# Second MLP of a two-layer decoder: u put together by VectorE, the norm's shift added in the last chunk, all low parts of the chunks on VectorE

### What does this kernel compute?

```python
h = layer_norm(DEEPNORM_ALPHA * h + (1 + g_m) * y, ln_g[2 * layer], ln_b[2 * layer])
u = modulate(h, sh_f, sc_f)                       # h * (1 + sc_f) + sh_f
y = jnp.square(jax.nn.relu(u @ mlp_w_up[layer])) @ mlp_w_down[layer]     # width 1024 -> 4096 -> 1024
h = layer_norm(DEEPNORM_ALPHA * h + (1 + g_f) * y, ln_g[2 * layer + 1], ln_b[2 * layer + 1])
```

### What does the change do?

1. GpSimd's work at the beginning of the second MLP goes: putting u together is now VectorE's (`raw_part`, one quarter each in downward steps 0, 1, 3 and 6), and `resid` is only multiplied by the gain row there, all eight tiles by VectorE (`scaled_turned`), one in each upward step.
2. The shift row is added in the last chunk. It is loaded anew after that chunk's first product, scaled by ScalarE and added by GpSimd to tiles 0 to 3 during the upward half, by VectorE to tiles 4 to 7 during the downward half. The rows of the last norm go to another place (`h_blocks[:, 4:6]`) and are loaded earlier.
3. The low parts of P6, P5 and P3's downward weights are made by VectorE in each chunk (`down_low`), at three places among its additions.
4. The sums of u keep their low parts in other temporary places (`sum_parts`): P7's stays where the ring has its place, so it isn't loaded back for chunk 1; P4 and P5 share one pair of places, so P5's high part waits for the store of P4's. The order is P7, P4, P6, P5 instead of P7, P6, P4, P5, and the weight rows of the first chunk of seven are all loaded at once.
5. Small shifts in the order of a chunk: VectorE's `up_add(5, 0)` stands before the low part of P3, ScalarE makes the high parts of P5 and P3 before the second of two squares, and in the last chunk VectorE's and ScalarE's parts of the downward weights are spread otherwise.

```diff
-            pool.wait_ge(rows_ready, 3)
-            for t in range(T // 2, T):
-                pool.wait_ge(tr_done, 2 * (TR_LN2 + t) + 2)
-                step.mark(pool.tensor_tensor(resid[:, t, 0:D], resid[:, t, 0:D], lnrows[:, 0, :], ALU.mult))
+            first = both_start(FIRST["mlp1"], CHUNKS - 1)
+            pool.wait_ge(group_done, first + 2)
+            pool.dma_start(lnrows[:, 1, :], consts["ln_b"][2].partition_broadcast(P)).then_inc(rows_in, 16)
+            pool.wait_ge(rows_ready, 4)
+            pool.wait_ge(dve_evac, DVE_BEFORE[first])
+            for t in range(T // 2):
                 pool.tensor_tensor(resid[:, t, 0:D], resid[:, t, 0:D], lnrows[:, 1, :], ALU.add).then_inc(h_by_pool, 1)
-            pool.wait_ge(lo_stored, 48)
-            for n, (k, t) in enumerate(((0, 0), (1, 0), (0, 1), (1, 1))):
-                pool.wait_ge(group_done, FIRST["mlp1"] + (6 if n < 2 else 8))
-                pool.tensor_tensor(quarter(u_whole, k, t), fr(quarter(uhi, k, t)), fr(quarter(ulo, k, t)),
-                                   ALU.add).then_inc(raw_again, 1)
-            with pool.Fori(0, len(SEVEN)) as i:
-                for product in DOWNS[4:]:
...
-                    pool.tensor_tensor(place_r(D_LO[product]), place(D_LO[product]), fr(place_r(D_HI[product])),
-                                       ALU.subtract).then_inc(w_low_by_pool, 1)
...
+            def raw_part(where):
+                v.wait_ge(lo_stored, 48)
+                v.tensor_tensor(quarter(u_whole, *where), fr(quarter(uhi, *where)), fr(quarter(ulo, *where)),
+                                ALU.add).then_inc(raw_again, 1)
...
                 if d == 11:
-                    v.wait_ge(sum_lo_stored[2], 16)
                     first_up_sum(0, 0)
                     third_up_sum(0, 0)
                 if d == 12:
+                    u_sum_low(3)
+                if d == 13:
+                    both_up_low("P7", 0, 0)
+                if d == 14:
+                    v.wait_ge(sum_lo_stored[2], 32)
                     second_up_sum(0, 0)
-                if d == 13:
+                if d == 15:
                     fourth_up_sum(0, 0)
...
+            def scaled_turned(t):
+                v.wait_ge(tr_done, 2 * (TR_LN2 + t) + 2)
+                v.wait_ge(rows_ready, 3)
+                v.tensor_tensor(resid[:, t, 0:D], resid[:, t, 0:D], lnrows[:, 0, :], ALU.mult).then_inc(h_written, 1)
...
+                    landed = sum_lo_stored[n - 1] if n else ring_in[0]
+                    sp.dma_start(dst[:, h * size:(h + 1) * size, :], fr(low)).then_inc(landed, 16)
...
+                up_add(5, 0, H22)
                 both_up_low("P3", q, i)
                 inner_low("P1", H11)
-                up_add(5, 0, H22)
+                up_add(5, 1, H22)
                 inner_low("P2", H12)
-                up_add(5, 1, H22)
...
                 add("P7", 3)
+                down_low("P6")
...
-                add("P6", 0, 1, 2)
+                add("P6", 0)
+                down_low("P5")
+                add("P6", 1, 2)
                 inner_low("P3", H12)
                 add("P6", 3)
-                add("P5", 0, 1)
+                add("P5", 0)
+                down_low("P3")
+                add("P5", 1)
...
+                if t < T // 2:
+                    v.wait_ge(h_by_pool, t + 1)
+                else:
+                    v.wait_ge(h_written, 3 * T + t + 1 - T // 2)
                 dst = resid[:, t, nh * HALF:(nh + 1) * HALF]
                 v.tensor_tensor(dst, ps[:, g % RING, :], dst, ALU.add).then_inc(dve_evac, 1)
+                if nh == 0 and t < T // 2:
+                    whole = resid[:, T // 2 + t, 0:D]
+                    v.wait_ge(rows_ready, 4)
+                    v.tensor_tensor(whole, whole, lnrows[:, 1, :], ALU.add).then_inc(h_written, 1)
```

More of the change, by code:

```diff
@@ L511, in build @@
         u_sum_lo = sem("u_sum_lo")
-        sum_lo_stored = [sem(f"sum_lo_stored{n}") for n in range(4)]
+        sum_lo_stored = [sem(f"sum_lo_stored{n}") for n in range(1, 4)]
         u_hi_whole = sem("u_hi_whole")
@@ L635, in ring_slot, with sum_parts @@
             return hlo[:, 2 * n - 2:2 * n, :].rearrange("p a (k n) -> p (a k) n", k=2)
[L637 to L643, removed]
+        SUM_PLACES = (("P7", (0, 1)), ("P4", (1, 0)), ("P6", (1, 1)), ("P5", (0, 0)))
+        def sum_parts(n):
+            product, where = SUM_PLACES[n]
+            raw, own = quarter(u_whole, *where), quarter(ulo, *where)
+            if product == "P7":
+                return [(raw, quarter(uhi, *where), own)]
+            temps = [stage[:, h, :].bitcast(F32R).rearrange("p (f n) -> p f n", f=2) if product == "P6" else
+                     place_r((AS2, AS4)[h]) for h in range(2)]
+            return [(raw[:, 2 * h:2 * h + 2, :], temps[h], temps[h]) for h in range(2)]
         def up_bank(first, product, f):
@@ L710, in _, with store_sum @@
             sp.wait_ge(group_done, FIRST["mlp1"] + 8)
-            up_row("a11", 0, 0)
-            up_row("a12", 0, 0)
-            for n, (product, where, tmp) in enumerate(SUM_PLACES):
+            for name in CHUNK_ROWS[4:]:
+                up_row(name, 0, 0)
+            def store_sum(n):
                 sp.wait_ge(u_sum_lo, n + 1)
[L715 to L720, removed]
+                dst, parts = ulo_dram[UPS.index(SUM_PLACES[n][0])], sum_parts(n)
+                for h, (_, _, low) in enumerate(parts):
+                    size = 4 // len(parts)
+                    landed = sum_lo_stored[n - 1] if n else ring_in[0]
+                    sp.dma_start(dst[:, h * size:(h + 1) * size, :], fr(low)).then_inc(landed, 16)
+            for n in range(3):
+                store_sum(n)
+            sp.wait_ge(sum_lo_stored[1], 32)
             down_row("b12", 0, 0)
             down_row("b22", 0, 0)
-            sp.wait_ge(sum_lo_stored[0], 16)
-            ring_load("P7")
+            store_sum(3)
             after(first, 0, 0)
-            sp.wait_ge(sum_lo_stored[2], 16)
+            sp.wait_ge(sum_lo_stored[0], 32)
             ring_load("P4")
             ring_load("P2")
+            sp.wait_ge(sum_lo_stored[2], 32)
             with sp.Fori(0, len(SEVEN)) as i:
@@ L1498, in _, with sum_high, high_in_place @@
             act.wait_ge(group_done, FIRST["mlp1"] + 8)
[L1499 to L1501 removed]
+            def sum_high(n):
+                act.wait_ge(u_sums, (2, 4, 3, 4)[n])
+                if n == 2:
                     act.wait_ge(loads_used, N_STAGE)
[L1503 to L1510 removed]
+                if n == 3:
+                    act.wait_ge(sum_lo_stored[0], 32)
+                for raw, hi, _ in sum_parts(n):
+                    last = act.activation(hi, raw, ACT.Copy)
+                last.then_inc(u_sum_hi, 1)
+            def high_in_place(n):
+                where = SUM_PLACES[n][1]
+                act.wait_ge(u_sum_lo, n + 1)
+                act.activation(quarter(ulo, *where), quarter(u_whole, *where), ACT.Copy).then_inc(u_hi_whole, 1)
+            first = both_start(FIRST["mlp1"], 1)
+            sum_high(0)
+            sum_high(1)
+            sum_high(2)
+            high_in_place(1)
+            high_in_place(2)
+            sum_high(3)
             both_up_hi(first, "P7", 0, 0, -16)
+            high_in_place(3)
             with act.Fori(0, len(SEVEN)) as i:
@@ L1986, in mlp_chunk @@
                         low(load0 + u, w)
-                    if residual and u in (2, 4, 6, 7):
+                    if beside:
+                        residual(u)
+                    elif residual and u in (2, 4, 6, 7):
                         residual((2, 4, 6, 7).index(u))
@@ L1995, in mlp_chunk @@
                         residual(3 + d // 3)
[L1996 to L1999 removed]
+                    v.wait_ge(h_written, before + (t + 1 if residual else T))
                     v.wait_ge(group_done, g + 1)
```

94 lines of the change are left out of this document (41 added, 53 removed).

### What did one profiled run look like?

How to read it: one execution, slowest core, us unless ns; L and a number is a source line. 1 busy time by engine, 2 the same in 40 slices (tenths; PEclk the granted TensorE clock), 3 DMA queues, 4 the chain that set the end, 5 groups by cost and what they waited for, 6 DMA issues and landing times.

```text
span 2180.2 us, 28637 instructions
## 1 busy us (share of the span) xinstructions
PE 2105.5 (97%) x9816; PEld 1700.6 (78%) x9816; DVE 1508.2 (69%) x2332; ACT 882.3 (40%) x1525; POOL 297.5 (14%) x255
## 2 busy tenths in 40 slices
PE   6999999999999999999999999997799999999998
PEld 5888888878888888888887766676678888888876
DVE  7424666678677677677678566767878788778766
ACT  4201455162224234224247466545235434533542
POOL 0000220010011010010110022325301011011004
PEclk9999999999999999999999999998899999999999
DMA  7444643314323423323122101210364433533532
GB/s 293 138 105 126 123 119 112 111 31 134 118 77 105 123 69 115 110 78 121 58 97 92 47 20 39 69 49 20 116 230 156 172 117 135 202 125 110 189 106 97
DMA packets 77265, 242.67 MB, mean 111 GB/s; under 512 B 8368, under 2 KB 8544, under 8 KB 73216
## 3 DMA queue, kind: packets, MB, share of 16 engines
q1 hardware_dynamic: 67888, 217.08, 30.1%
q0 software_dynamic: 4944, 16.96, 3.7%
q10 hardware_dynamic: 4352, 7.56, 0.9%
HBM read 225.81 MB, written 15.76 MB: 111 GB/s over the span
## 4 chain that ended last, share of the span: by engine, by line
PE 82%; DVE 8%; ACT 3%; DMA 3%; issue 2%; SPq 1%; POOL 1%; ACTq 0%; DVEq 0%; POOLq 0%
PE ps L2627 25%; PE ps L2629 24%; PE ps L2628 24%; DMA stage<-in_stream 2%; PE ps L3092 1%; PE ps L3122 1%; PE ps L3106 1%; DVE ulo L1876 1%; DVE wlo L1592 1%; PE ps L2730 1%; DMA resid<-in_xt 1%; ACT whi L956 1%; DVE stage L1587 1%; PE ps L2871 1%; PE ps L2856 1%
## 5 line engine op out<-in xcount | busy, mean ns | idle before, releaser
L2629 PE MATMUL ps<-uhi,wlo 128*128 128x512 f32 x760 | 296.8, 391 | 0.0
L2627 PE MATMUL ps<-uhi,whi 128*128 128x512 f32 x704 | 277.2, 394 | 14.5 <-DVE ulo L1876 10.6
L2627 PE MATMUL ps<-whi,uhi 128*128 128x512 f32 x704 | 287.2, 408 | 2.6 <-ACT resid L1303 2.2
L2629 PE MATMUL ps<-whi,ulo 128*128 128x512 f32 x704 | 275.2, 391 | 0.0
L2628 PE MATMUL ps<-ulo,whi 128*128 128x512 f32 x704 | 275.2, 391 | 0.0
L2628 PE MATMUL ps<-wlo,uhi 128*128 128x512 f32 x704 | 274.6, 390 | 0.0
L2627 PEld LDWEIGHTS ps<-uhi,whi 128*128 128x128 f32 x704 | 132.8, 189 | 46.6 <-DVE ulo L1876 11.5
L2629 PEld LDWEIGHTS ps<-uhi,wlo 128*128 128x128 f32 x760 | 143.4, 189 | 30.2
L2627 PEld LDWEIGHTS ps<-whi,uhi 128*128 128x128 f32 x704 | 132.2, 188 | 38.6 <-issue 9.7
L2629 PEld LDWEIGHTS ps<-whi,ulo 128*128 128x128 f32 x704 | 132.1, 188 | 28.8
L2628 PEld LDWEIGHTS ps<-ulo,whi 128*128 128x128 f32 x704 | 132.9, 189 | 27.2
(11 more groups left out here) (430 smaller groups left out, 4643.7 us busy)
## 6 DMA issues: line engine op xcount, KB each, us to landing
stage<-in_stream SPq DMA_DIRECT2D x248, 512.0 KB, 3.6
hlo<-ulo_dram SPq DMA_DIRECT2D x28, 1024.0 KB, 4.8
ulo<-ulo_dram SPq DMA_DIRECT2D x21, 1024.0 KB, 5.3
w_whole<-in_stream SPq DMA_DIRECT2D x14, 512.0 KB, 5.5
aux<-in_early SPq DMA_DIRECT2D x8, 512.0 KB, 7.5
early_place<-in_early SPq DMA_DIRECT2D x8, 512.0 KB, 13.8
resid<-in_xt SPq DMA_DIRECT2D x8, 512.0 KB, 15.5
resid<-in_x POOLq DMA_DIRECT2D x8, 512.0 KB, 10.0
```

The source lines that it names most:

```text
L2627: pe.matmul(dst, left_hi, right_hi, start=start, stop=False, skip_group_check=more)
L2629: return pe.matmul(dst, left_lo, right_hi, start=False, stop=stop, skip_group_check=more)
```

### What were the times without the change?

| | |
|---|---|
| median of 3 runs | 2184.2 us (2183.64 to 2184.84) |
| the profiled execution | 2181.93 us |
| its span in the profile | 2180.2 us |
| TensorE busy | 2105.5 us (97%) |
| VectorE busy | 1508.2 us (69%) |
| ScalarE busy | 882.3 us (40%) |
| GpSimd busy | 297.5 us (14%) |
| chunk 0 of the second MLP | about 1497 to 1619 us |
| six middle chunks | about 1619 to 2086 us |

### Faster or slower?

Change in run time: -1.0%.

The changed kernel takes 2160.7 us (median of 4 runs, 2160.07 to 2161.65); the kernel before took 2183.9 us beside it. The ratio is 0.9895 [0.9878, 0.9912]: faster by 23 us where I had forecast 32. The forecast was 2152, its own range 2147 to 2157, the stated range 2146 to 2164. The profiled execution took 2161.26 us, span 2159.4.

What follows compares the result with a forecast made beforehand. TensorE was taken to be bound by its own work, its long waits due to VectorE slowed by GpSimd. Gains of 26.0 + 4.8 + 1.2 = 32.0 us gave 2149.9 profiled, 2152 us as median; own range 2147 to 2157, stated 2146 to 2164.

Steps and rivals of the forecast that it cites:

- my own signs: Trace: no TensorE wait above 3.5 us after 1500 us, clock near 1.00; chunks of 78 us or MLP waits above 5 refute.
- Part 1: Beginning of the second MLP: GpSimd's work leaves, both long waits go; gain 26.0 us, from 21 to 28.
- First wait: Chunk 0, last low parts of u: TensorE's wait of 9.91 us falls to 0.6, gain 9.3.
- Second wait: Chunk 0, upward half: 11.94 us for the eighth weight block goes; 2.9 at the third block comes; gain 12.4 with clock.
- The clock after the second wait: Chunk 0: 2.2 us of low clock go; no slow stretch counted behind the third block's new 2.9 us wait.
- P4's wait: Turn from chunk 0 to the first middle chunk: 1.8 us of waiting, gain 1.4; bounds gain 3.2, loss 1.2.
- My rival on loads and stores taking the front's place: Weight loads, or store and reload of P4 and P5, hold TensorE: price 4 to 12 us, say 2160; chance 12%.
- Middle chunks: Part 2, six middle chunks: 0.95 us goes with the short wait, 0.15 comes; net 0.8 a chunk, 4.8 in all.
- Last chunk: Part 3: short waits worth 3.25 us go, 2.0 of new waits beside GpSimd's additions come; gain 1.2, between -1.3 and 3.2.
- The rival of the lock in the last chunk: GpSimd's additions get ahead of gate and P1's low part: price 4.5 instead of 2.0, plus drift, 2156; chance 8%.
- VectorE at the bank of P7: Middle chunks: VectorE's longer queue uses up 1.0 us of slack before P7; 0 to 0.3 us of wait, say 0.15.
- the rival that VectorE bounds the chunks: Middle chunks: half of the low parts' 3.4 us shows, a chunk takes 78.4 us, time 2161; chance 10%.

Runs made afterwards that it cites:

- The idle instructions: Changed kernel plus eight two-operand GpSimd instructions on thrown-away data where the kernel before had its shift additions, ScalarE waiting for their end: 2173.3 us.
- u on GpSimd: Changed kernel, but GpSimd puts u together again in four instructions of 2048 columns at their old places: 2169.7 us, ratio 0.9941.
- store-first run: Changed kernel, but SP issues the store of P5's low part ahead of the loads of b12 and b22: 2157.4 us, ratio 0.9876.
- the last version: Changed kernel with store first, shift additions on VectorE, three low parts on GpSimd, P4's reload ahead of b12 and b22, shift row loaded later: 2144.9 us.
- The order alone: Kernel before with only the new order of VectorE's additions and ScalarE's high parts in the first seven chunks: 2175.1 us, ratio 0.9962.
- later additions: Changed kernel, but GpSimd's four shift additions in the last chunk start after its sixth upward group: 2155.1 us, ratio 0.9862.
- those two runs: Changed kernel with GpSimd's four last-chunk shift additions started after the sixth upward group (2155.1 us), or with VectorE making all shift additions (2154.5 us).
- the first of the combined kernels: Changed kernel with the store of P5's low part ahead of b12 and b22, and all shift additions on VectorE: 2151.3 us, ratio 0.985.

### Why was the prediction right, and what it sized wrongly?

The direction and the mechanism of the two long waits were right, and 23 of the 32 us came. The time lies in the stated range, which had been carried to 2164 for the rivals, and outside the forecast's own 2147 to 2157. By my own signs the prediction failed in part: a wait above 5 us in the MLP was to make it wrong, and there is one of 5.9; waits of 5.9 and 4.0 stand where none above 3.5 was to be, and the granted clock was 0.52 to 0.66 behind three waits where it was to be near 1.00. The ledger sets the steps against their sizes: Part 1 gave 7.0 less than forecast, the middle chunks 2.2 more, the last chunk 4.9 less, and 1.4 were lost ahead of all of it.

- **First wait** (forecast 0.6 left): 0.70. **Second wait** (third block 2.9, eighth none): 2.79 and none. The walk along VectorE's queue with the costs of the earlier trace rows was exact to about 0.1 us. The idle instructions and u on GpSimd show each cause by itself.
- **The clock after the second wait** (counted at nothing): 1.4 us. The wait alone doesn't decide it: with u on GpSimd again the same place had 2.83 us of wait and kept 1.00 in the five microseconds behind it.
- **P4's wait, the term that failed** ("I put 1.8 us of waiting there", bounds 0 and 4.4): 5.9 us and about 2.1 at 1.2 GHz. Part 1 gave 19.0 instead of 26.0, and this term is most of the 7.0 that are missing: before had 3.2 us of short waits at that place, so I booked a gain of 1.4 and got a loss of 4.8, 6.2 less. I took a store's 3.9 us from the earlier trace rows, from a stretch in which no load stood ahead of it. SP's order puts 1 MB of loads ahead, and the same kind of store took 8.4 us. My rival on loads and stores taking the front's place (12%) named this mechanism, and at too low a chance. That its "say 2160" is also the time is partly luck: its 8 us were for this wait alone, which cost 6.2, and the last chunk's loss and the middle chunks' gain made up the rest. The store-first run takes half of the wait away and the last version all but 0.4.
- **Middle chunks** (forecast 0.8 a chunk, the low parts counted as used-up slack): 1.16. The order alone is worth 1.44, since delays of 0.1 to 0.2 us at the starts of other products go with the 0.69 us wait; the three low parts on VectorE take 0.28 back, where the forecast had 0.15. I had these two the right way round and the first too small.
- **Last chunk** (forecast 2.0 of new waits, bounds 0 and 4.5; a gain of 1.2): a loss of 3.7. One wait of 4.0 and the 1.2 GHz behind it (2.8 us) make 6.8 against the 3.25 that went, 3.5 of the loss. The rival of the lock in the last chunk (8%) is what happened, and I priced it without the clock. Two things add up in that wait, and the runs part them: GpSimd's lengthening, 2.8 us (later additions), and the late load, 1.1 to 1.3 us in those two runs and 0.4 in the first of the combined kernels, gone in the last version (row loaded later).
- **VectorE at the bank of P7** (forecast 0 to 0.3 us of wait): the row above shows 0.24, and it goes when GpSimd makes the low parts. So the slack was used up as the walk along the queue had it, and the rival that VectorE bounds the chunks (78.4 us) did not come.

What stays open: why P4's wait in the first middle chunk grows as the front gets shorter. A plausible reading, not shown, is that the transfers issued between 1591 and 1595 us, 4 MB in all, set a fixed time there: at the 363 to 381 GB/s of the windows above they take about 11 us by my estimate. It was not tried with fewer bytes.

### What carries over to other kernels?

Before taking work off an engine, ask whom it holds up while it runs, not who waits for its result: here neither TensorE nor VectorE waited for a result of GpSimd in the second MLP, and yet its work made both long waits. When the wait goes, the next thing late is a transfer: price it with what stands ahead of it in the issuing queue at that moment, not with its time in a quiet stretch. And price a long wait with the slow clock behind it: all waits of 4 us and more cost 1.6 to 3.0 us more here, the shorter ones sometimes.

### What did the runs show of the hardware?

- Beside GpSimd's additions of 1024 columns, VectorE's instructions and GpSimd's are both lengthened, as if they took turns: 3.37 and 3.38 us instead of 1.22 for VectorE, and 12.31 / 4 = 3.1 us instead of 2.4 for GpSimd. I had not expected that GpSimd is lengthened too.
- Waits of 4.0 to 11.9 us were each followed at once by a stretch at 1.2 GHz that cost 1.6 to 3.0 us; waits of 1.1 to 1.3 us at P1 by none. In between it went both ways. The wait of 2.8 us in chunk 0 was followed by 1.4 us of loss in three profiles (the changed kernel, the store first, the additions later) and by none in five, the last version among them (2.78 us, below); at P4 waits of 2.95 and 3.07 us were followed by 1.5 us. Of four waits of 1.7 to 1.9 us three were followed by none and one by 1.7 us of loss (the order alone, 1.86 us); so was one of 2.23 us (the idle instructions), but not one of 2.16 (the order alone, chunk 0).

```profile
1525.94 0.50 PE L2684 MATMUL ps<-uhi,whi 128*128 128x512 f32 x1 [2.78 <-DVE wlo L1611]
```
```profile
1527.00:1529.00 2.00, 2.00 (x10) 1.67 (x9) 1.30 (x3) 0.63 (x1) 0.00 (x0) 1.00 1.03 412
```

  What decides there stays open. It makes about 1.4 us of difference at a place where the kernels' instructions are the same.
- A 512 KB store took 4.2 us with no load ahead and 8.4 us behind two loads of 512 KB.
